# PEER retrieval: scores and best keys of the three dense token tiles moved from the scores stage into the selection stage

**Profile.** The page is one execution under the profiler, slowest core; times in us unless marked ns, Lnnn a source line. Parts: engine busy times, 40 slices in busy tenths (PEclk is TensorE's granted clock), DMA queues, the critical chain, the costliest instruction groups (busy, mean ns, idle before and its releaser), DMA issues. The chain is left out here.

```text
span 4377.0 us, 50040 instructions
## 1 busy us (share of the span) xinstructions
PE 4093.4 (94%) x17278; PEld 2310.6 (53%) x17278; DVE 2834.8 (65%) x6191; ACT 868.7 (20%) x1479; POOL 638.1 (15%) x548
## 2 busy tenths in 40 slices
PE   7999989899999899999998777998999989999998
PEld 4767655555555555444444555565555545544443
DVE  1676644766679687666645675367778967766663
ACT  3121112122234311000002253211114421100000
POOL 0000000012211132222210000001221222222220
PEclk9999999999999999999999999999999999999999
DMA  4111141199989999999961000116998999999994
GB/s 157 48 47 48 59 155 68 42 346 378 374 304 373 357 384 361 388 398 386 391 260 52 24 1 30 66 49 259 354 340 331 377 349 382 379 394 400 386 391 155
DMA packets 290624, 1099.15 MB, mean 251 GB/s; under 512 B 30576, under 2 KB 130032, under 8 KB 221424
## 3 DMA queue, kind: packets, MB, share of 16 engines
q0 software_dynamic: 74752, 539.00, 31.2%
q1 hardware_dynamic: 140784, 309.99, 20.1%
q10 hardware_dynamic: 74880, 247.50, 14.6%
HBM read 1004.36 MB, written 92.01 MB: 250 GB/s over the span
## 5 line engine op out<-in xcount | busy, mean ns | idle before, releaser
L827 POOL DMA_INDIRECT room_p<-in_uv,ga_eidx_p x512 | 620.4, 1212 | 3068.6 <-DVEq L854 1921.5
L1368 PE MATMUL ex_psF_p<-ex_vst_p,ex_gh_p 128*128 128x512 f32 x1920 | 841.9, 594 | 11.2 <-DVE ex_gh_p L1446 5.5
L933 PE MATMUL sl_psH_p<-eh_spare_p,eh_ust_p 128*128 128x384 f32 x1920 | 638.6, 492 | 23.5 <-PEq L667 23.2
L853 DVE SCALAR_TENSOR_TENSOR ga_acc_p<-room_p,ga_ge_p,ga_acc_p 128x1024 f32<-128x1024 f32 x504 | 625.2, 1282 | 21.5 <-issue 1.3
L839 DVE CUSTOM_DVE_ANT_0 room_p<-room_p,hx_p 128x1024 f32<-128x1024 f32 x512 | 605.9, 1220 | 33.5 <-DMA room_p<-in_uv,ga_eidx_p 18.8
L1368 PEld LDWEIGHTS ex_psF_p<-ex_vst_p,ex_gh_p 128*128 128x128 f32 x1920 | 363.7, 191 | 448.7 <-issue 436.1
L933 PEld LDWEIGHTS sl_psH_p<-eh_spare_p,eh_ust_p 128*128 128x128 f32 x1920 | 364.0, 192 | 275.1 <-issue 37.6
L933 PE MATMUL gt_psH_p<-eh_spare_p,eh_ust_p 128*128 128x384 f32 x1152 | 494.5, 520 | 12.5 <-ACT eh_ge_p L942 9.0
L1368 PE MATMUL ex_psF_p<-eh_ust_p,ex_gh_p 128*128 128x512 f32 x1152 | 499.6, 592 | 0.0
L1368 PEld LDWEIGHTS ex_psF_p<-eh_ust_p,ex_gh_p 128*128 128x128 f32 x1152 | 219.2, 190 | 275.2 <-issue 275.2
L712 PE MATMUL ps_psA_p<-room_p,ps_wst_p 128*128 128x128 f32 (+1 forms) x1024 | 287.1, 440 | 16.3 <-ACTq L150 16.3
(11 more groups left out here) (241 smaller groups left out, 4389.7 us busy)
## 6 DMA issues: line engine op xcount, KB each, us to landing
eh_ust_p<-in_uT SPq DMA_DIRECT2D x256, 512.0 KB, 8.4
ex_vst_p<-in_uv ACTq DMA_DIRECT2D x160, 512.0 KB, 8.1
gates<-gt_gs_p ACTq DMA_DIRECT2D x24, 2048.0 KB, 12.1
ex_gst_p<-gates SPq DMA_DIRECT2D x128, 384.0 KB, 14.9
eh_ust_p<-in_uv ACTq DMA_DIRECT2D x96, 512.0 KB, 8.5
hidden<-eh_ge_p ACTq DMA_DIRECT2D x192, 192.0 KB
ex_est_p<-hidden SPq DMA_DIRECT2D x192, 192.0 KB, 14.0
rec_wst<-in_ada_w SPq DMA_DIRECT2D x48, 512.0 KB, 5.4
```

The lines of the kernel that those rows point to most:

```text
L827: self.nc.gpsimd.indirect_dma_start(self.slot[s % self.RING], None, self.uv, bass.IndirectOffsetOnAxis(self.eidx[:, s:s + 1], 0)).then_inc ...
L853: nc.vector.scalar_tensor_tensor(acc[:], row, self.gw[:, s:s + 1], acc[:], op0=ALU.mult, op1=ALU.add)
L933: last = self.nc.tensor.matmul(self.psH[m % 2][:, 0:TD], self.ust[m % self.RAW][:, k, :], self.h_all[:, k, :], start=(k == 0), stop=(k == ...
L1368: last = nc.tensor.matmul(psF[:, t, x, :], gh[n % 3][:, P * t:P * t + P], vbuf[vslot[n]][:, BANK * x:BANK * x + BANK], start=(n == 0), sto ...
```

**Old kernel.**

| | before |
|---|---|
| time, median of 3 (us) | 4381.51 (4375.68 to 4387.94) |
| profiled execution: its time / its span (us) | 4378.52 / 4377.0 |
| PE busy (us, share) | 4093.4 (94%) |
| DVE busy | 2834.8 (65%) |
| ACT busy | 868.7 (20%) |
| DMA, mean over the span | 251 GB/s |

**Reference program.**

```python
def _peer(x, w_q, sub_keys, u, v):
    q = (x @ w_q).reshape(T, PEER_HEADS, 2, PEER_DQ_HALF)          # 8 heads, 2 halves of 128
    s = jnp.einsum('thpd,hpnd->thpn', q, sub_keys)                 # 128 keys for each head and half
    s1, i1 = lax.top_k(s[:, :, 0], 16)
    s2, i2 = lax.top_k(s[:, :, 1], 16)
    cand = (s1[..., :, None] + s2[..., None, :]).reshape(T, PEER_HEADS, 256)
    cidx = (i1[..., :, None] * 128 + i2[..., None, :]).reshape(T, PEER_HEADS, 256)
    best, pos = lax.top_k(cand, 16)
    eidx = jnp.take_along_axis(cidx, pos, axis=-1)
    gate = jax.nn.softmax(best, axis=-1)
    # for each token: sum over its 8*16 experts of gate * gelu(u[e] . x) * v[e]
```

**Change tried.** The scores stage computes queries, scores and best keys of the two gathered tiles only (256 columns in place of 640). The selection stage handles the two gathered tiles, then, before the dense ones, 16 steps on VectorE, each of them the best keys of one (head, half) for the three dense tiles and one more pair, so that 44 pairs lie in this stage and 64 in the last. TensorE does the 16 queries (384 columns) and scores of the dense tiles between the hidden blocks, at places that a table (`query_places`) gives. Modulation pieces of the first layer come after the last query, over fewer blocks. Query and score buffers lie in the room of `h_hi` and `h_lo` (the bfloat16 split of the dense inputs), so that split is computed in the gates stage. The transposes of the gathered tiles' inputs (`hx`) come right after the first query, and VectorE instead of ScalarE copies them out. In the scores stage:

```diff
-                    for tok, col in segments():
-                        last = nc.tensor.matmul(psA[s % 2][:, col], wst[s][:, k, :], hT[:, k, tok],
-                                                start=(k == 0), stop=(k == KD - 1))
+                    last = nc.tensor.matmul(psA[s % 2][:, 0:TG], wst[s][:, k, :], hT[:, k, TD:T],
+                                            start=(k == 0), stop=(k == KD - 1))
...
-                for t in range(NT):
+                for t in range(NG):
...
             query(0, 0, True)
+            for g in range(NG):
+                for k in range(KD):
+                    last = nc.tensor.transpose(psT[g][:, P * k:P * k + P], hT[:, k, TD + P * g:TD + P * g + P],
+                                               cst.ident[:])
+                last.then_inc(turned, 1)
...
-            nc.scalar.activation(h_hi[:], hT[:, :, 0:TD], ACT.Copy).then_inc(split, 1)
...
+def best_keys(nc, dve, sc, sc2, v8, i8, tiles, top):
+    for t in range(tiles):
+        nc.vector.max(v8[:, t, 0:8], sc[:, t, :])
+    dve.drain()
+    for t in range(tiles):
+        nc.vector.max_index(i8[:, t, 0:8], v8[:, t, 0:8], sc[:, t, :])
+        nc.vector.match_replace(sc2[:, t, :], v8[:, t, 0:8], sc[:, t, :], -3e38)
+    dve.drain().then_inc(top, 1)
+    for t in range(tiles):
+        nc.vector.max(v8[:, t, 8:16], sc2[:, t, :])
+    dve.drain()
+    for t in range(tiles):
+        nc.vector.max_index(i8[:, t, 8:16], v8[:, t, 8:16], sc2[:, t, :])
+    dve.drain()
```

The tables, and the selection stage:

```diff
+KEYS_TIME, KEYS_PAIRS, KEYS_LEAD = 4.4, 1, 30.0
+QUERY_TIME, BLOCK_TIME = 5.8, 5.2
...
+        for _ in range(NS if o == NG - 1 else 0):
+            keys.append((t, len(done)))
+            t += KEYS_TIME
+            for _ in range(KEYS_PAIRS):
+                t += PAIR_TIME
+                done.append(t)
...
+def query_places(tiles, span, keys):
+    total, t, made, due, begin = NS * QUERY_TIME + tiles * BLOCK_TIME, 0.0, 0, [], []
+    for m in range(tiles):
+        for _ in range(2):
+            if made < NS and (keys[made][0] - KEYS_LEAD) * total < t * span:
+                made, t = made + 1, t + QUERY_TIME
+        due.append(made)
+        begin.append(t * span / total)
+        t += BLOCK_TIME
+    return due, begin + [span + 1.0]
...
         def _(act):
...
                     eh.gelu(act, m - 1)
+                    for n in queries(m - 1):
+                        act.wait_ge(spr, n + 1)
+                        if n >= 2:
+                            gather.gelu(act, keys_at[n - 2][1])
+                            act.wait_ge(top, n - 1)
+                        nc.scalar.activation(sc[n % 2].rearrange("p t x -> p (t x)"), psB[n % 2][:, 0:TD],
+                                             ACT.Copy).then_inc(scp, 1)
+                for n in queries(m):
+                    act.wait_ge(qpr, n + 1)
+                    if n >= 2:
+                        act.wait_ge(spr, n - 1)
+                    nc.scalar.activation(qT[n % 2], psA[n % 2][:, 0:TD], ACT.Copy).then_inc(qcp, 1)
...
         def _(pe):
...
+                for n in queries(m):
+                    pe.wait_ge(w_in[n % 4], 16 * (n // 4) + 16)
+                    if n >= 2:
+                        pe.wait_ge(qcp, n - 1)
+                    for k in range(KD):
+                        last = nc.tensor.matmul(psA[n % 2][:, 0:TD], wst[n % 4][:, k, :], eh.h_all[:, k, :],
+                                                start=(k == 0), stop=(k == KD - 1))
+                    last.then_inc(qpr, 1)
                 eh.pe(pe, m)
+                for n in queries(m):
+                    pe.wait_ge(qcp, n + 1)
+                    if n >= 2:
+                        pe.wait_ge(scp, n - 1)
+                    for t in range(ND):
+                        last = nc.tensor.matmul(psB[n % 2][:, P * t:P * t + P], qT[n % 2][:, P * t:P * t + P],
+                                                wst[n % 4][:, KD, :], start=True, stop=True)
+                    last.then_inc(spr, 1)
...
         def _(dve):
...
+                for n in range(NS if o == NG - 1 else 0):
+                    dve.wait_ge(scp, n + 1)
+                    best_keys(nc, dve, sc[n % 2], sc2, v8, i8, ND, top)
+                    nc.vector.tensor_copy(vals[:, 0:ND, n, :], v8)
+                    nc.vector.tensor_copy(idxs[:, 0:ND, n, :, :], i8.unsqueeze(3).to_broadcast([P, ND, TK, 2]))
+                    dve.drain()
+                    for _ in range(KEYS_PAIRS):
+                        gather.pair(dve)
```

And in the gates stage:

```diff
+                if n == 2:
+                    dve.wait_ge(rounded, 1)
+                    nc.vector.tensor_tensor(h_lo[:], eh.h_all, h_hi[:], ALU.subtract)
...
+            nc.scalar.activation(h_hi[:], eh.h_all, ACT.Copy).then_inc(rounded, 1)
```

More of the change, by code:

```diff
@@ L660, in _, with peer_scores @@
             dve.drain()
-def peer_scores(nc, cst, modT, wqk, h_hi, h_lo, hx, room, vals, idxs, eh, tag):
-    NS = 2 * PH
+NS = 2 * PH
+def peer_scores(nc, cst, modT, wqk, hx, room, vals, idxs, eh, tag):
+    TG = NG * P
     with nc.cleanup_on_exit(), ExitStack() as ctx:
@@ L671, in peer_scores @@
         wst = [sb(f"ps_wst{s}", [P, KD + 1, P]) for s in range(4)]
[L672 to L678, removed]
+        qT = [sb(f"ps_qT{s}", [P, TG]) for s in range(2)]
+        sc = [sb(f"ps_sc{s}", [P, NG, P]) for s in range(2)]
+        sc2 = sb("ps_sc2", [P, NG, P])
+        v8, i8 = sb("ps_v8", [P, NG, TK]), sb("ps_i8", [P, NG, TK], U32)
+        psT = [ctx.enter_context(nc.psum_tensor(f"ps_psT{s}" + tag, [P, 2 * BANK], F32)) for s in range(NG)]
+        psA = [ctx.enter_context(nc.psum_tensor(f"ps_psA{s}" + tag, [P, BANK], F32)) for s in range(2)]
+        psB = [ctx.enter_context(nc.psum_tensor(f"ps_psB{s}" + tag, [P, BANK], F32)) for s in range(2)]
+        norm = Norm(nc, ctx, cst, "_ps" + tag, modT, 1, sq, hT, psT[0])
         w_in = [sem(f"ps_w_in{s}") for s in range(4)]
@@ L684, in peer_scores @@
         seen = sem("ps_seen")
-        split = sem("ps_split")
         turned = sem("ps_turned")
@@ L719, in score @@
                 pe.wait_ge(sfree, n + 1)
-                for t in range(NT):
-                    last = nc.tensor.matmul(psB[s % 2][:, C0 + P * t:C0 + P * t + P], qT[s % 2][:, P * t:P * t + P],
+                for t in range(NG):
+                    last = nc.tensor.matmul(psB[s % 2][:, P * t:P * t + P], qT[s % 2][:, P * t:P * t + P],
                                             wst[s][:, KD, :], start=True, stop=True)
@@ L733, in _ @@
                 score(NS // 4 - 1, s)
[L734 to L739, removed]
         @block.scalar
@@ L751, in _ @@
                     act.wait_ge(qpr, n + 1)
-                    nc.scalar.activation(qT[s][:], psA[s][:, C0:C0 + T], ACT.Copy)
+                    nc.scalar.activation(qT[s][:], psA[s][:, 0:TG], ACT.Copy)
                     act.drain()
@@ L757, in _ @@
                     act.wait_ge(top, n + 1)
-                    nc.scalar.activation(sc[s][:].rearrange("p t x -> p (t x)"), psB[s][:, C0:C0 + T], ACT.Copy)
+                    nc.scalar.activation(sc[s][:].rearrange("p t x -> p (t x)"), psB[s][:, 0:TG], ACT.Copy)
                     act.drain()
@@ L761, in _ @@
                     act.sem_inc(sfree, 1)
-            for g in range(NG):
-                act.wait_ge(turned, g + 1)
-                nc.scalar.activation(hx[:, g, :], psA[g][:, 0:D], ACT.Copy)
         @block.vector
@@ L769, in _ @@
             dve.sem_inc(top, 2)
-            dve.wait_ge(split, 1)
-            nc.vector.tensor_tensor(h_lo[:], hT[:, :, 0:TD], h_hi[:], ALU.subtract)
+            for g in range(NG):
+                dve.wait_ge(turned, g + 1)
+                nc.vector.tensor_copy(hx[:, g, :], psT[g][:])
             with dve.Fori(0, NS // 2) as i:
@@ L776, in _ @@
                     dve.sem_inc(seen, 1)
-                    for t in range(NT):
-                        nc.vector.max(v8[:, t, 0:8], sc[s][:, t, :])
+                    best_keys(nc, dve, sc[s][:], sc2[:], v8[:], i8[:], NG, top)
+                    nc.vector.tensor_copy(vals[:, ND:, ds(n, 1), :].rearrange("p t a k -> p t (a k)"), v8[:])
+                    nc.vector.tensor_copy(idxs[:, ND:, ds(n, 1), :, :].rearrange("p t a k e -> p t (a k) e"),
+                                          i8[:].unsqueeze(3).to_broadcast([P, NG, TK, 2]))
                     dve.drain()
[L780 to L793, removed]
+def best_keys(nc, dve, sc, sc2, v8, i8, tiles, top):
[12 more added lines that the diff above has]
+    dve.drain()
 class Gather:
@@ L964 @@
 PAIR_TIME = 5.4
+KEYS_TIME, KEYS_PAIRS, KEYS_LEAD = 4.4, 1, 30.0
+QUERY_TIME, BLOCK_TIME = 5.8, 5.2
 def select_times(pairs):
-    t, ex, row, done = 0.0, [], [], []
+    t, ex, row, done, keys = 0.0, [], [], [], []
     for o in range(NT):
@@ L980, in select_times, with peer_select @@
                 done.append(t)
-    return t, ex, row, done
-def peer_select(nc, cst, vals, idxs, pk, gather, eh, tiles, pairs, tag, ada=None):
+        for _ in range(NS if o == NG - 1 else 0):
```

(59 more changed lines are left out.)

**After the run.** Slower: a run takes 1.6% more time than it did.

| | before | after |
|---|---|---|
| time, median (us) | 4381.12 (4375.68 to 4387.94, 4 runs) | 4450.41 (4446.64 to 4452.59, 4 runs) |
| ratio to before, 95% interval | | 1.0156 (1.0139 to 1.0174) |
| profiled execution: its time / its span | 4378.52 / 4377.0 | 4446.64 / 4445.1 |

What follows compares the result with a forecast made beforehand. TensorE was taken to bound the kernel wherever the change touches it. Savings at the scores stages' ends, selection waits and the inputs' split summed to -10 + 15 + 4 = +9 us: 4390 us, range 4360 to 4425 us.

Steps and rivals of the forecast that it cites:

- TensorE's work is moved and not removed: Scores and selection stages: 94 us of TensorE's work leave each scores stage and 94 us enter each selection.
- fewer pairs among the experts buy nothing: Experts stage: 16 fewer pairs bring no gain, as TensorE is busy for 697.65 of 700 us.
- The sum for VectorE in selection: Second layer's selection: VectorE needs about 251 us plus 150 us for what moves in, 401 us, against TensorE's 404 us.
- The price of two tied chains: Second layer's selection: equally long VectorE and TensorE chains, tied through ScalarE's fixed order, lose 10 us to waits.
- The strongest way to slower: Selection, mostly second layer: VectorE's 46.7 us of waits stay, adding some 40 us, about 4425 us total; chance of slower 0.37.
- The step that failed most: First layer's selection: tied chains lose 5 us, less than in the second, as modulation gives TensorE more work afterwards.
- VectorE would not be the longer chain here: First layer's selection: modulation gives TensorE more work afterwards (390 us before), so only 5 us are lost.
- The end of the scores stage: End of each scores stage: shorter last keys on VectorE and earlier transposes cut TensorE's gap, saving 5 us per layer.
- The input's split in the gates stage: Gates stage: splitting the inputs there costs about 2 us per layer.

**Why the prediction was wrong.**

The main cause of the slowdown: the change put 16 more pairs, and the best keys of three tiles, on VectorE into the selection stage. In the second layer VectorE then needed more time than TensorE and held it up, directly and through ScalarE. In the first layer the next layer's modulation was squeezed into 35 hidden blocks in place of 58 besides, and its weights, asked for by the same rule as before and loaded next to the pairs' rows, came too late: TensorE waited 23.3 us for them, 2.8 us before. With 28 pairs in that stage as before, and the modulation's weights asked for one block earlier, the kernel took 4366.31 us in place of 4450.41; its first layer's selection was 59.3 us shorter, its second layer's 24.9 us. The one edit alone gave 4390.88 us, the other alone 4419.53 us.

1. **That TensorE's work is moved and not removed was right.** TensorE's busy time in a scores stage fell from 161.1 to 68.5 us, 92.6 us, and with the waits taken away the second layer's selection held 406.9 us of it in place of 313.2, 93.7 us more. 94 us had been estimated. So there was little to gain that could have paid for a wait: with both waits gone, the two scores and the two selection stages together were 12 us shorter than before the change.

2. **That fewer pairs among the experts buy nothing was right.** The experts stage of the second layer took 815.5 us after 815.8 us; TensorE was busy for 696 to 698 of 700 us of it before and after.

3. **The sum for VectorE in selection was too low: 401 us predicted, and the stage took 434 us.** It was put level with TensorE (404 us); VectorE's is the longer chain: it waited only 2.6 us for ScalarE and 10.9 us for rows, and the same stage took 409 us, 25 us less, once pairs were taken from it. Some terms of the miss: the 12.0 us of idle time before rows were used, subtracted as slack, did not go but became 16.5 us, of which 10.9 us (8.3 before) are waits for the first rows that are fetched after the first selection; one step of best keys and a pair took 10.0 us (14 steps in 140 us of the trace), 160 us in place of 150; and the 310 us that it started from had been cut at the ends of the stage, which is 315.3 us long. With these put right the sum is 315.3 - 46.7 + 160 = 429 us. A stage's need on an engine that waits is its whole length less only those waits that another engine's pace causes.

4. **The price of two tied chains, 10 us in the second layer, was 25 us.** The mechanism named was the right one: ScalarE runs hidden GELUs, query copies and the pairs' GELUs in one order. Before, VectorE waited 45.1 us for ScalarE in the second layer's selection; with the change 2.6 us, and ScalarE waited 139.7 us for VectorE's dot products. TensorE, whose copies and GELUs stand behind them, paused 19.7 us: 10.1 us for rows that VectorE selects, 6.9 us for query copies, 2.5 us at the stage's end. With 28 pairs VectorE waited for ScalarE again, 57.8 us, and TensorE paused 2.1 us; its products, the same in number, then took 407.0 in place of 414.3 us, at a mean granted clock of 0.99 in place of 0.97. The strongest way to slower, as the prediction put it, was that VectorE's 46.7 us would stay; they vanished, and the loss came from the other end of the same tie.

5. **The step that failed most is the first layer: 5 us predicted, 48 us lost** (its selection grew by 145.5 us, of which 97.8 us are the queries and scores that came in). The modulation was counted as extra TensorE work that would hide VectorE's length; its loads weren't priced. (The 390 us that the prediction gave for this stage were the length of a stretch that runs 31 us into the next stage; the stage took 366.0 us.) That VectorE would not be the longer chain here was right: by the sum of point 3 it needed 366.0 - 93.3 + 160 = 433 us (an estimate; 93.3 us was its wait for ScalarE's GELUs before), and in the part with the modulation it waited 80.3 us for ScalarE, ScalarE 5.4 us for its dot products.

   The modulation's 48 pieces now fall into 35 blocks in place of 58, about 1.4 to a block. ScalarE asks for weights up to four pieces past the count of the block before, which is now about two blocks ahead of their use, some 12 us (an estimate, 5 to 6 us a block in the trace), and a load took 10.1 us (median) to land at a DMA share of 0.91. TensorE waited 23.3 us for weights (2.8 us before).

   Four measurements size it: beginning the modulation late in the kernel before costs 12.0 us of that stage by itself; asking one block earlier in the changed kernel gives back 27.8 us; going back to 28 pairs gives back 41.3 us; both together give 59.3 us, less than the two apart, so they overlap. The wait for weights is then 1.9 us though the pieces lie in only 31 blocks, so crowding by itself need not cost anything. With the earlier loads the part with the modulation still took 251 us at a DMA share of 0.99 and 392 GB/s: there the pairs' rows and the weights filled the DMA engines. Of the pairs' 41 us, the 10.0 us that TensorE waited for query copies are the tie of point 4 again (up to the first modulation piece ScalarE waited 107.9 us for dot products). The rest wasn't separated: fewer rows on the DMA engines, and other places of the queries and pieces, since the kernel's tables are worked out from the pairs.

6. **The waits cost more than their own length.** From the first modulation piece on, the same 1450 TensorE instructions kept it busy for 247.3 us at a mean granted clock of 0.93, and for 236.6 us at 0.97 once loads came earlier: some 11 us, next to 17 us less of pauses. The mean lies between the two levels of 1.2 and 2.4 GHz: after a pause TensorE ran for a while at the lower one. After a wait of 6.0 us for weights a hidden block took 7.97 us, the next one 5.43 us (TensorE's groups: start, us, what, the wait before; then the stretches of the two blocks, as above):

```profile
1155.85 1.03 PE L87 MATMUL sl_psA_p<-sl_wst_p,cond 128*2 128x128 f32 x16 [5.98 <-DMA sl_wst_p<-in_ada_w]
1156.81 1.87 PE L97 MATMUL sl_mod_cols_p<-pick,sl_rows_p 128*128 128x2 f32 x8
1158.54 7.97 PE L936 MATMUL sl_psH_p<-eh_spare_p,eh_ust_p 128*128 128x384 f32 x16
1166.44 0.62 PE L87 MATMUL sl_psA_p<-sl_wst_p,cond 128*2 128x128 f32 x16
1166.99 5.43 PE L936 MATMUL sl_psH_p<-eh_spare_p,eh_ust_p 128*128 128x384 f32 x16
...
1158.50:1166.40 7.90, 7.90 (x17) 4.21 (x17) 6.33 (x12) 0.00 (x0) 0.00 (x0) 0.67 0.43 180
1166.90:1172.40 5.50, 5.50 (x28) 3.02 (x24) 3.40 (x4) 0.34 (x2) 0.62 (x1) 1.00 0.76 279
```

With both waits taken away the mean clock of that part was 1.00. The Trainium skill says the same in "TensorE: Matmul & The Clock Gate", section "HAM oscillation — how this bites in real kernels": waits for DMA between bursts of products let the clock fall, and the next products run slow. The trace agrees, with these numbers.

7. **Small terms.** The end of the scores stage was to give 5 us per layer: TensorE's idle time in the stage fell only from 12.9 to 10.6 us in the first layer and to 9.4 us in the second. The input's split in the gates stage was to cost 2 us: the gates stages came out 4.6 and 0.9 us shorter.

**What to carry to other kernels.**

Moving work between stages that are both bound by the same engine gains little there (12 us of 192 here, with the waits gone), and what decides is the room of the other engines in the stage that receives it: take the stage's length, subtract only the waits that another engine's pace causes, add what moves in, and compare. Look at which of two tied engines waits for the other; when that turns round, an engine with a fixed order in between hands every delay on to the third. When periodic work is squeezed into fewer steps, look at how far ahead its loads are asked for, against the time that they take to land under the load of that stretch (here about 12 us, an estimate, against 10.1 us in the median was too tight), and count their bytes with what already fills the DMA engines in that stretch.

**What the runs showed of the hardware.**

With one core at work, the DMA engines moved 98.4 MB in 251 us, 392 GB/s on average at a DMA share of 0.99: weights, gathered rows, and some 7 MB of hidden values that were stored. The loads alone make about 363 GB/s (an estimate, with the 37 stores of 192 KB taken off). The Trainium skill, "DMA: Bandwidth & Descriptors", section "Where 436 GB/s comes from", gives about 358 GB/s per core, half of a stack's, as what binds transfers between HBM and SBUF, and 435 GB/s for the ports. This stretch ran above the first and below the second, and here the measurement decides; no run shows two cores at work.
